# A decoder layer in 18 passes on 8 cores: 24 residual additions moved from VectorE to Pool, and new places in pass 16

## The chip, the cores and the metric

One Trainium2 chip, all 8 cores, one launch. The cores run the same program on different data (four cores for each of the two sequences); they exchange nothing while they run. The metric is the device time in microseconds of the slowest core. Engines are named as in the profile: PE (TensorE), ACT (ScalarE), DVE (VectorE), POOL (GpSimd, "Pool" below), SP (SyncE, which only issues transfers here).

## The reference

One layer of a hybrid decoder: a half-step SwiGLU network, a mixer (a gated linear recurrence beside attention in a sliding window), and a second half-step SwiGLU network. Each is wrapped in two normalizations and added to its input:

```python
x = x + 0.5 * rms_norm(swiglu(rms_norm(x, ffn1_pre_g), ffn1_w_gu, ffn1_w_down), ffn1_post_g)
y = hybrid_mixer(rms_norm(x, mix_pre_g), ...)
x = x + rms_norm(y, mix_post_g)
x = x + 0.5 * rms_norm(swiglu(rms_norm(x, ffn2_pre_g), ffn2_w_gu, ffn2_w_down), ffn2_post_g)
```

x is (2, 8192, 1024) in float32, the inner width of the SwiGLU is 2816. The additions `x + ...` are what the change moves, for some tiles.

## The kernel before, in words

Each core works on tiles of 512 tokens. A tile is held as 8 chunks (m = 0 to 7) of 128 partitions x 512 float32. X[0] and X[1] hold two tiles of x in turn, y holds the output of a SwiGLU, ycat holds that of the mixer. The program has 18 SwiGLU steps s = 0 to 17; a pass of the schedule is one step: 22 pieces `gu` (gate and up projections, 16 matmuls each, L572 and L578), then 8 pieces `down` (22 matmuls each, L602). Steps 13 to 17 finish the core's own tiles, i = 0 to 4, through mixer and second SwiGLU; for i = 3 and 4 the mixer's output projection (`op`, L558) comes at the end of passes 15 and 16 and feeds the very next SwiGLU step. Pass 16 takes some 200 us.

All engines run in program order, and wait for each other with semaphores. The order is written out by hand: the table PLACES gives each side piece a place in its pass (0 to 21 is beside `gu` j, 22 to 29 beside `down` m; a negative one lies in the pass before), `schedule()` sorts the pieces by place, and each engine emits its part of each piece in that one order. A number in the table thus moves a piece past others on every engine that has a part in it.

Between two passes lies a joint. At joint 15/16 the order is: 8 `op` pieces; `fin o` (a sum of squares over the partitions by TensorE, L618, then Ln and Exp on ScalarE, L807 and L810, giving rs_o); 8 times `or` on VectorE (`or_`, L1127 and L1131: mo = mo * gain * rs_o, then X = X + mo); `sq f`, 8 squares of X on ScalarE (L794); `fin f` (L618, L807, L810, giving rs_n); `nr f`, 8 products on VectorE (L1019) that make hnf, the input of the next pass; `gu`. In the same stretch come the 8 `yr` of step 15 (L979 and L982: y = y * gain * rs_y, then X = X + y on the other tile), whose sum goes to the recurrence by `sq mx`, `fin mx` and `nr mx`. TensorE also has `down` 7 of pass 15 there, behind `fin o`, so it works while the first `or` run. Joint 16/17 is alike, with no `down` behind `fin o` and no `yr` in it before `gu` of pass 17. In each of these pairs the product and the addition are two VectorE instructions, and the second waits for the first.

VectorE's pair in `or_`:

```python
                ve.scalar_tensor_tensor(out=mo[:, m, :], in0=mo[:, m, :], scalar=vec[:, g:g + 1], in1=rs_o[:],
                                        op0=ALU.mult, op1=ALU.mult).then_inc(*S["dn2"](i, m))
                ve.wait_ge(*S["dn2"][i, m])
                xt = X[(13 + i) % 2]
                ve.tensor_tensor(out=xt[:, m, :], in0=xt[:, m, :], in1=mo[:, m, :], op=ALU.add).then_inc(*S["ob"](i, m))
```

Pool computes nothing before the change. It issues transfers: the weights of steps 13 to 15, picked with an index (L1186), and gathers of saved tiles (`hg` L1247 and L1249, `hl` L1263, `zg` L1280). SP issues all other transfers: weights (L1328), the stores of X (`zst`, L1384 and L1386), of hnm (`hst`, L1392 and L1394) and of the recurrence's h (`hs`, L1400).

Of the kernel before, what the change touches and what calls it, by code (L numbers as in the profile page):

```python
# [131 lines left out]
        "yr": [-1.44, -1.14, -1.04, -0.44, -0.04, .16, .36, .76], "zst": [-0.64, 6.27, 6.92, 26.66], "sq mx": [.02,  # L132
        .4, .47, .97, 1.15, 1.15, 1.53, 1.63], "fin mx": [1.77], "nr mx": [1.09, 1.51, 1.92, 1.93], "hst": [1.81],
# [189 lines left out]

SIGNALS = """gate up dhalf down yq ysq yend side sig gmul act lny rsy lno rso rs hn ya yb xls xcb at m1 m2 mt cv ix im hin
scan hst yc osq oq mx ngm esd ex ese den rec pn dn2 ob c8a c8d nsk zero""".split()
DMA_SIGNALS = (["c_vec", "c_idn", "c_wg", "c_mask", "c_tab", "xcp", "g_hn", "g_hp", "g_h", "g_z", "hnst", "tlst",
# [13 lines left out]
def emit(nc, known):  # L340
# [35 lines left out]
    with contextlib.ExitStack() as stack:  # L376
# [357 lines left out]
        def scalar(ac):  # L734
# [7 lines left out]
            def down(s, m):  # L742
                ac.wait_ge(*S["down"][s, m])
                bank = ps[down_turn[s, m] % 4]
                if s >= 2:
                    ac.wait_ge(*S["yb"][s - 1 if s > 2 else 0, m])
                if M0 <= s < M0 + 3:
                    ac.wait_ge(*S["ob"][s - M0, m])
                ac.activation(out=y_of(s, m), in_=bank[:], func=AF.Copy)  # L749
                if s < 2:  # L750
                    if m:
                        ac.wait_ge(*S["yq"][s, m - 1])
                elif m >= 2:
# [21 lines left out]
            def sq(kind, t, m):  # L775
                if m == 0 and (kind, t) in FIN_BEFORE:
                    ac.wait_ge(*S["side"][("fin",) + FIN_BEFORE[kind, t]])
                if kind == "f":
                    src = x_of(t)[:, m, :]
                    if t <= M0:  # L780
                        ac.wait_ge(*S["xld%d%d" % (t % 2, m if t > 1 else m // 4 * 4)][t])
                    else:
                        ac.wait_ge(*S["ob"][t - 13, m])
                elif kind == "mx":
                    src = x_of(t)[:, m, :]
                    ac.wait_ge(*S["yb"][t, m])
                elif kind == "ln":
                    src = ycat[:, m, :]
                    ac.wait_ge(*S["yc"][t, m])
                else:  # L790
                    src = ycat[:, 4 + m, :]
                    ac.wait_ge(*freed("pv", t, 3))
                    ac.wait_ge(*freed("pv", t, 2))
                ac.activation(out=sqn[m][:], in_=src, func=AF.Square).then_inc(*S["osq"](kind, t, m))  # L794
# [114 lines left out]
            def pv(i, qb):  # L909
# [49 lines left out]
        def vector(ve):  # L959
# [14 lines left out]
            def yr(s, m):  # L974
                g = SET_COL[SETS[s]]
                if m == 0:
                    ve.wait_ge(*S["rsy"][s])
                xt, ym, rs = x_of(s)[:, m, :], y_of(s, m), rs_o if s == 1 else rs_y
                ve.scalar_tensor_tensor(out=ym, in0=ym, scalar=gh[:, g + m:g + m + 1], in1=rs[:],  # L979
                                        op0=ALU.mult, op1=ALU.mult).then_inc(*S["ya"](s, m))  # L980
                ve.wait_ge(*S["ya"][s, m])
                ve.tensor_tensor(out=xt, in0=xt, in1=ym, op=ALU.add).then_inc(*S["yb"](s, m))  # L982
# [137 lines left out]
            def or_(i, m):  # L1120
                if m == 0:
# [44 lines left out]
        def gpsimd(po):  # L1166
# [85 lines left out]
            def hl(i):  # L1252
# [8 lines left out]
                if i > 3:  # L1261
                    po.wait_ge(*S["ob"][i - 1, 7])
                po.indirect_dma_start(out=ycat[:, 0:4, :].rearrange("p a b -> p (a b)"), out_offset=None,  # L1263
                                      in_=h_save[0:rows, :], in_offset=col).then_inc(*S["g_h"](i))

            def zg(i):
# [11 lines left out]
                if i == 0:  # L1278
# [13 lines left out]
            for u in range(1, NSLOT):  # L1292
                cast_load(u)
            po.dma_start(out=wgb[:].rearrange("p a b -> p (a b)"), in_=wg_d[:, :]).then_inc(*S["c_wg"]("wgb"))
            po.wait_ge(*S["c_tab"]["table"])
            does = {"gu": gu, "down": down, "lp": lp, "gp": gp, "q": q, "k": k_, "v": v, "op": op, "hg": hg, "hl": hl, "zg": zg,
                    "xcopy": xcopy}
# [9 lines left out]
        def sync(sp):  # L1307
# [69 lines left out]
            def zst(t, q):  # L1377

                sp.wait_ge(*S["yb"][t, 2 * q + 1])
                src = X[t % 2][:, 2 * q:2 * q + 2, :].rearrange("p a b -> p (a b)")  # L1380
# [157 lines left out]
```

## Time and profile before

| what | value |
|---|---|
| median of 3 runs | 2657.71 us (2657.13 to 2657.95) |
| the profiled execution | 2661.17 us |
| its span, slowest core (core 7) | 2659.6 us |
| spans of the 8 cores | 2647.3 to 2659.6 us |
| PE busy | 2552.4 us, 96% |
| DVE busy | 1543.6 us, 58% |
| ACT busy | 1443.3 us, 54% |
| POOL busy | 212.2 us, 8%, 262 instructions |
| mean granted TensorE clock | 0.984 to 0.987 of full speed |

The profile follows one execution on its slowest core. Its own time, 2661.17 us, is 3.46 us above the median of the runs. Busy time is summed over the whole span; the change touches two joints of some 20 us and the pass between them, so stretches are read one by one below. Times in rows are microseconds from the start of the span.

### The profile page before, as it was taken

The page shows a single profiled execution, that of the slowest core. Times are in us where ns is not written, and L with a number is a line of the kernel's source. Part 1 is how long each engine was busy: PE and PEld are TensorE (multiplying, and loading weights), DVE is VectorE, ACT ScalarE, POOL GpSimd, SP SyncE. Part 2 cuts the span into 40 slices and gives each one's busy share as a digit, 9 for nine tenths or more (in the row PEclk, how much of TensorE's full clock was granted, in tenths as well). Part 3 has the DMA queues.
Part 4 walks back from the last instruction along what each step waited for, and adds up shares of the span by engine and source line. Part 5 has one row for each costly group of instructions (what it writes and reads, how often), then busy time and mean ns, then how long its engine had stood idle before and what let it go on. Part 6 is the DMA issues. An engine that isn't in the chain of part 4 may idle for free.

```text
span 2659.6 us, 41726 instructions; the slowest of 8 cores (2647.3 to 2659.6 us)
## 1 busy us (share of the span) xinstructions
PE 2552.4 (96%) x12120; PEld 1151.0 (43%) x12120; DVE 1543.6 (58%) x2468; ACT 1443.3 (54%) x2421; POOL 212.2 (8%) x262
## 2 busy tenths in 40 slices
PE   6999999999999999999999999999999999899797
PEld 2444444444444444444444444444444444344343
DVE  3430776464646565656565765776855767477352
ACT  3122585546454646373737675785774757566421
POOL 1110000000000000000000000001222322000000
PEclk9999999999999999999999999999999999899898
DMA  9987567776867676868787666656556575364444
GB/s 209 170 147 142 144 162 193 175 186 172 201 164 203 173 211 170 215 174 231 191 248 197 209 187 178 205 152 185 170 171 227 172 229 162 117 210 142 151 153 132
DMA packets 177243, 480.50 MB, mean 181 GB/s; under 512 B 27712, under 2 KB 36032, under 8 KB 173568
## 3 DMA queue, kind: packets, MB, share of 16 engines
q1 hardware_dynamic: 135072, 356.67, 44.3%
q0 software_dynamic: 41952, 121.16, 22.0%
q8 instruction: 107, 1.75, 0.3%
q14 instruction: 112, 0.92, 0.1%
HBM read 454.72 MB, written 93.06 MB: 206 GB/s over the span
## 4 chain that ended last, share of the span: by engine, by line
PE 87%; DVE 4%; DMA 3%; ACT 3%; issue 2%; DVEq 0%; ACTq 0%; POOL 0%; SPq 0%; POOLq 0%
PE ps L602 24%; PE ps L572 24%; PE ps L578 23%; PE ps L558 9%; PE ps L618 2%; DMA s_ring<-bd 2%; PE ps L590 1%; PE ps L633 1%; PE ps L681 1%; DMA s_ring<-bgu,s_table 1%; PE ps L691 1%; DVE s_y L979 1%; DVE s_X L982 1%; DMA s_ring<-wgu 0%; DVE s_ycat L1127 0%
## 5 line engine op out<-in xcount | busy, mean ns | idle before, releaser
L572 PE MATMUL ps<-s_hnf,s_ring 128*128 128x512 bf16 x3168 | 760.4, 382 | 22.9 <-DVE s_hnf L1019 9.4
L578 PE MATMUL ps<-s_hnf,s_ring 128*128 128x512 bf16 x3168 | 753.4, 381 | 0.0
L602 PE MATMUL ps<-s_act,s_ring 128*128 128x512 bf16 x2992 | 668.5, 380 | 6.4 <-DMA s_ring<-bd 5.3
L740 ACT ACTIVATE s_sg<-ps 128x512 f32<-128x512 f32 x396 | 235.6, 595 | 520.0 <-PE ps L572 514.5
L965 DVE SCALAR_TENSOR_TENSOR s_sg<-s_sg,ps 128x512 f32<-128x512 f32 x396 | 271.1, 685 | 408.3 <-ACT s_sg L740 407.7
L572 PEld LDWEIGHTS ps<-s_hnf,s_ring 128*128 128x128 bf16 x3168 | 307.2, 98 | 405.3 <-issue 53.4
L578 PEld LDWEIGHTS ps<-s_hnf,s_ring 128*128 128x128 bf16 x3168 | 311.3, 98 | 377.1 <-issue 6.9
L602 PEld LDWEIGHTS ps<-s_act,s_ring 128*128 128x128 bf16 x2992 | 291.0, 98 | 361.3 <-issue 16.5
L971 DVE TENSOR_TENSOR s_act<-ps,s_sg 128x512 bf16<-128x512 f32 x374 | 258.7, 692 | 73.8 <-PE ps L578 48.0
L558 PE MATMUL ps<-s_hnm,s_ring 128*128 128x512 bf16 x832 | 194.7, 381 | 5.9 <-DVE s_hnm L1019 3.7
L794 ACT ACTIVATE s_sqn<-s_X 128x512 bf16<-128x512 f32 x256 | 155.3, 624 | 62.8 <-DVE s_X L982 45.1
L749 ACT ACTIVATE s_y<-ps 128x512 f32<-128x512 f32 x136 | 80.2, 590 | 178.0 <-PE ps L602 174.7
L1019 DVE SCALAR_TENSOR_TENSOR s_hnf<-s_X,s_vec,s_rs_n 128x512 bf16<-128x512 f32 x136 | 93.3, 746 | 142.7 <-ACT s_rs_n L810 142.1
L979 DVE SCALAR_TENSOR_TENSOR s_y<-s_y,s_gh,s_rs_y 128x512 f32<-128x512 f32 x136 | 101.3, 745 | 71.8 <-ACT s_rs_y L773 71.8
L558 PEld LDWEIGHTS ps<-s_hnm,s_ring 128*128 128x128 bf16 x832 | 81.0, 98 | 105.6 <-issue 10.5
L816 ACT ACTIVATE s_xl<-ps 128x512 f32<-128x512 f32 x64 | 38.1, 596 | 153.8 <-DVE s_xl L1026 124.9
L618 PE MATMUL ps<-s_sqn,s_ones 128*128 128x512 bf16 x328 | 86.4, 391 | 30.4 <-ACT s_sqn L794 28.9
L740 ACT ACT_TABLE_LOAD x70 | 89.8, 1283 | 33.5 <-PE ps L572 32.5
L1034 DVE SCALAR_TENSOR_TENSOR s_xc<-s_xl,s_vec,s_xc 128x512 f32<-128x512 f32 x128 | 96.1, 751 | 12.1 <-DVE s_xc L1034 0.5
L982 DVE TENSOR_TENSOR s_X<-s_X,s_y 128x512 f32<-128x512 f32 x128 | 88.6, 692 | 14.7 <-DVE s_y L979 1.8
L1072 DVE TENSOR_TENSOR_SCAN s_hseq<-s_a_t,s_hsin,s_i_t 128x512 f32<-128x512 f32 x64 | 82.2, 1284 | 17.0 <-DMA h_save<-s_hseq 8.3
L1186 POOL DMA_INDIRECT s_ring<-bgu,s_table x66 | 65.7, 995 | 298.3 <-PE ps L578 157.1
(164 smaller groups left out, 2192.2 us busy)
## 6 DMA issues: line engine op xcount, KB each, us to landing
s_ring<-bgu SPq DMA_DIRECT2D x286, 512.0 KB
s_ring<-bd SPq DMA_DIRECT2D x208, 352.0 KB
s_ring<-bwin SPq DMA_DIRECT2D x114, 256.0 KB
s_X<-xs SPq DMA_DIRECT2D x80, 256.0 KB, 4.6
z_save<-s_X SPq DMA_DIRECT2D x32, 512.0 KB, 5.4
s_ring<-wgu POOLq DMA_DIRECT2D x22, 512.0 KB
bgu<-s_ring SPq DMA_DIRECT2D x22, 512.0 KB, 7.7
bgu<-wgu POOLq DMA_DIRECT2D x22, 512.0 KB, 9.3
```

The source lines that it names most:

```text
L558: ins = pe.matmul(bank[:, 0:rhs.shape[2]], lhsT=slot(key)[:, kk * 128:(kk + 1) * 128], rhs=rhs[:, kk, :], start=(kk == 0), stop=(kk == 7))
L572: ins = pe.matmul(bg[:], lhsT=w[:, kk * 256:kk * 256 + 128], rhs=hnf[s % 2][:, kk, :], start=(kk == 0), stop=(kk == 7))
L578: ins = pe.matmul(bu[:], lhsT=w[:, kk * 256 + 128:kk * 256 + 256], rhs=hnf[s % 2][:, kk, :], start=(kk == 0), stop=(kk == 7))
L602: ins = pe.matmul(bank[:], lhsT=w[:, kk % HJ * 128:(kk % HJ + 1) * 128], rhs=act_of(s, kk), start=(kk == 0), stop=(kk == NJ - 1))
L618: ins = pe.matmul(bank[:], lhsT=ones[:], rhs=sqn[kk][:], start=(kk == 0), stop=(kk == n - 1))
L740: ac.activation(out=sg[n % 2][:], in_=ps[2 * (n % 2)][:], func=AF.Tanh, scale=0.5).then_inc(*S["sig"](s, j))
L794: ac.activation(out=sqn[m][:], in_=src, func=AF.Square).then_inc(*S["osq"](kind, t, m))
L965: ve.scalar_tensor_tensor(out=sg[n][:], in0=sg[n][:], scalar=1.0, in1=ps[2 * n][:], op0=ALU.add, op1=ALU.mult).then_inc(*S["gmul"](s, j))
L971: ve.tensor_tensor(out=act_of(s, j), in0=ps[2 * n + 1][:], in1=sg[n][:], op=ALU.mult).then_inc(*S["act"](s, j))
L979: ve.scalar_tensor_tensor(out=ym, in0=ym, scalar=gh[:, g + m:g + m + 1], in1=rs[:], op0=ALU.mult, op1=ALU.mult).then_inc(*S["ya"](s, m))
L982: ve.tensor_tensor(out=xt, in0=xt, in1=ym, op=ALU.add).then_inc(*S["yb"](s, m))
L1034: ve.scalar_tensor_tensor(out=x_c[:], in0=xl[:, c, kk:kk + NT], scalar=cw(c, kk), in1=x_c[:], op0=ALU.mult, op1=ALU.add).then_inc(*S["cv"] ...
```

## The change

The addition of 24 of the residual pairs moves from VectorE to Pool: those of `yr` for step 15 (8), and of `or` for i = 3 and i = 4 (8 each). VectorE keeps their products. Pool gets two pieces, `yr` and `or`, in the common order; each waits for VectorE's product of its chunk. What read the sum (ScalarE's squares and copies, SP's stores, Pool's gather `hl`) now waits on new semaphores, ybp and obp. All other residual pairs stay on VectorE. In PLACES, only the table of pass 16 is new.

```diff
+        def z_added(t, m):
+            return S["ybp" if t == 15 else "yb"][t, m]
+
+        def mix_added(i, m):
+            return S["obp" if i >= 3 else "ob"][i, m]
...
@@ vector, yr
                 ve.scalar_tensor_tensor(out=ym, in0=ym, scalar=gh[:, g + m:g + m + 1], in1=rs[:],
                                         op0=ALU.mult, op1=ALU.mult).then_inc(*S["ya"](s, m))
+                if s == 15:
+                    return
                 ve.wait_ge(*S["ya"][s, m])
                 ve.tensor_tensor(out=xt, in0=xt, in1=ym, op=ALU.add).then_inc(*S["yb"](s, m))
...
@@ vector, or_
                                         op0=ALU.mult, op1=ALU.mult).then_inc(*S["dn2"](i, m))
+                if i >= 3:
+                    return
                 ve.wait_ge(*S["dn2"][i, m])
...
@@ gpsimd
+            def yr(s, m):
+                if s == 15:
+                    xt = x_of(s)[:, m, :]
+                    po.wait_ge(*S["ya"][s, m])
+                    po.tensor_tensor(out=xt, in0=xt, in1=y_of(s, m), op=ALU.add).then_inc(*S["ybp"](s, m))
+
+            def or_(i, m):
+                if i >= 3:
+                    xt = X[(13 + i) % 2][:, m, :]
+                    po.wait_ge(*S["dn2"][i, m])
+                    po.tensor_tensor(out=xt, in0=xt, in1=mixed(i)[:, m, :], op=ALU.add).then_inc(*S["obp"](i, m))
...
@@ PLACES, pass 16
-        "yr": [-1.44, -1.14, -1.04, -0.44, -0.04, .16, .36, .76], "zst": [-0.64, 6.27, 6.92, 26.66], "sq mx": [.02,
+        "yr": [-1.34, -1.14, -0.94, -0.74, -0.34, -0.14, .06, .46], "zst": [1.07, 1.57, 3.27, 6.27], "sq mx": [-0.43,
...
-        14.74], "ls": [7.29, 8.72, 11.58, 15.91], "hs": [8.19, 9.16, 12.76, 15.61], "yend": [-1.66], "yn": [-1.55],
-        "hg": [-2.51], "q": [9.49, 10.25, 11.15, 11.25], "k": [11.28], "v": [15.05], "hl": [15.06], "sc": [11.69,
+        15.54], "ls": [7.39, 9.22, 12.78, 16.71], "hs": [8.23, 9.8, 13.66, 17.74], "yend": [-1.76], "yn": [-1.75],
+        "hg": [4.4], "q": [9.89, 10.45, 11.55, 11.65], "k": [9.49], "v": [13.35], "hl": [14.22], "sc": [11.69, 12.31,
```

On VectorE, the program of before at joint 15/16, from the last products that feed `op` to the first pair of pass 16 (of each run of alternating pairs the first is shown: 8 of `or`, then 3 of `yr`, and 2 of `yr` after hnf):

```order
L1019 SCALAR_TENSOR_TENSOR s_hnm<-s_ycat,s_vec,s_rs_o 128x512 x4
L1127 SCALAR_TENSOR_TENSOR s_ycat<-s_ycat,s_vec,s_rs_o 128x512
L1131 TENSOR_TENSOR s_X<-s_X,s_ycat 128x512
...
L979 SCALAR_TENSOR_TENSOR s_y<-s_y,s_gh,s_rs_y 128x512
L982 TENSOR_TENSOR s_X<-s_X,s_y 128x512
...
L1019 SCALAR_TENSOR_TENSOR s_hnf<-s_X,s_vec,s_rs_n 128x512 x8
```

The same place in the changed program:

```order
L1029 SCALAR_TENSOR_TENSOR s_hnm<-s_ycat,s_vec,s_rs_o 128x512 x4
L1137 SCALAR_TENSOR_TENSOR s_ycat<-s_ycat,s_vec,s_rs_o 128x512 x8
L987 SCALAR_TENSOR_TENSOR s_y<-s_y,s_gh,s_rs_y 128x512 x4
L1029 SCALAR_TENSOR_TENSOR s_hnf<-s_X,s_vec,s_rs_n 128x512 x8
L987 SCALAR_TENSOR_TENSOR s_y<-s_y,s_gh,s_rs_y 128x512 x2
L973 SCALAR_TENSOR_TENSOR s_sg<-s_sg,ps 128x512
L979 TENSOR_TENSOR s_act<-ps,s_sg 128x512
L987 SCALAR_TENSOR_TENSOR s_y<-s_y,s_gh,s_rs_y 128x512 x2
```

VectorE has 22 instructions between the last hnm and hnf before, and 12 now; one product of `yr` more lies ahead of hnf (4 instead of 3).

On Pool, the end of its program before (the first row is the last load of weights that it issues, for step 15):

```order
L1186 DMA s_ring<-bd_1,s_table 128x1408
L1247 DMA s_hnf<-hn_save,s_table 128x4096
L1249 DMA s_hnp<-tail_save,s_table 128x1024
L1263 DMA s_ycat<-h_save,s_table 128x2048
L1280 DMA s_X<-z_save,s_table 128x4096
```

And now:

```order
L1198 DMA s_ring<-bd_1,s_table 128x1408
L1306 TENSOR_TENSOR s_X<-s_X,s_ycat 128x512 x8
L1300 TENSOR_TENSOR s_X<-s_X,s_y 128x512 x8
L1259 DMA s_hnf<-hn_save,s_table 128x4096
L1261 DMA s_hnp<-tail_save,s_table 128x1024
L1275 DMA s_ycat<-h_save,s_table 128x2048
L1292 DMA s_X<-z_save,s_table 128x4096
L1306 TENSOR_TENSOR s_X<-s_X,s_ycat 128x512 x8
```

The 16 additions of joint 15/16 stand behind Pool's last load of weights and ahead of its gathers for i = 4; the 8 of joint 16/17 stand last.

## Rows read from the trace of the kernel before

**Rows 1.** The page: busy time by engine; shares of the chain that ended last.

```profile
PE 2552.4 (96%) x12120; PEld 1151.0 (43%) x12120; DVE 1543.6 (58%) x2468; ACT 1443.3 (54%) x2421; POOL 212.2 (8%) x262
...
PE 87%; DVE 4%; DMA 3%; ACT 3%; issue 2%; DVEq 0%; ACTq 0%; POOL 0%; SPq 0%; POOLq 0%
```

**Rows 2.** Busy time in three stretches: joint 15/16, inside pass 16, joint 16/17.

```profile
core 7: us, PE busy (x) PEld busy (x) DVE busy (x) ACT busy (x) POOL busy (x), PEclk, DMA share, GB/s
2299.50:2322.00 22.50, 11.83 (x33) 3.23 (x32) 20.95 (x31) 8.20 (x14) 0.00 (x0) 0.70 0.26 89
2332.00:2486.00 154.00, 149.00 (x782) 68.84 (x782) 96.90 (x165) 94.85 (x188) 3.86 (x4) 1.00 0.59 180
2504.30:2525.50 21.20, 9.17 (x17) 1.79 (x18) 16.31 (x24) 6.35 (x10) 0.00 (x0) 0.55 0.01 4
```

**Rows 3.** Timeline of VectorE at joint 15/16: start us, duration us, operation.

```profile
2299.56 0.75 DVE L1127 SCALAR_TENSOR_TENSOR s_ycat<-s_ycat,s_vec,s_rs_o 128x512 f32<-128x512 f32 x1 [17.75 <-ACT s_rs_o L810]
2300.42 0.69 DVE L1131 TENSOR_TENSOR s_X<-s_X,s_ycat 128x512 f32<-128x512 f32 x1
...
2310.62 0.69 DVE L1131 TENSOR_TENSOR s_X<-s_X,s_ycat 128x512 f32<-128x512 f32 x1
2311.23 0.74 DVE L979 SCALAR_TENSOR_TENSOR s_y<-s_y,s_gh,s_rs_y 128x512 f32<-128x512 f32 x1
...
2315.35 0.69 DVE L982 TENSOR_TENSOR s_X<-s_X,s_y 128x512 f32<-128x512 f32 x1
2315.96 5.38 DVE L1019 SCALAR_TENSOR_TENSOR s_hnf<-s_X,s_vec,s_rs_n 128x512 bf16<-128x512 f32 x8
```

**Rows 4.** Timeline of ScalarE at joint 15/16.

```profile
2298.69 0.63 ACT L810 ACTIVATE s_rs_o<-s_rs_o 128x512 f32<-128x512 f32 x1
...
2312.92 0.69 ACT L807 ACTIVATE s_rs_n<-ps,s_epsb 128x512 f32<-128x512 f32 x1 [0.88 <-PE ps L618]
2313.70 0.63 ACT L810 ACTIVATE s_rs_n<-s_rs_n 128x512 f32<-128x512 f32 x1
```

**Rows 5.** Timeline of TensorE at joint 15/16.

```profile
2316.85 5.22 PE L572 MATMUL ps<-s_hnf,s_ring 128*128 128x512 bf16 x8 [4.09 <-DVE s_hnf L1019]
...
2331.66 0.38 PE L618 MATMUL ps<-s_sqn,s_ones 128*128 128x512 bf16 x1 [1.07 <-ACT s_sqn L794]
```

**Rows 6.** Timeline of VectorE at joint 16/17.

```profile
2504.35 0.75 DVE L1127 SCALAR_TENSOR_TENSOR s_ycat<-s_ycat,s_vec,s_rs_o 128x512 f32<-128x512 f32 x1 [21.57 <-ACT s_rs_o L810]
...
2515.41 0.69 DVE L1131 TENSOR_TENSOR s_X<-s_X,s_ycat 128x512 f32<-128x512 f32 x1
2519.56 5.39 DVE L1019 SCALAR_TENSOR_TENSOR s_hnf<-s_X,s_vec,s_rs_n 128x512 bf16<-128x512 f32 x8 [3.46 <-ACT s_rs_n L810]
```

**Rows 7.** Timeline of TensorE at joint 16/17.

```profile
2520.46 5.22 PE L572 MATMUL ps<-s_hnf,s_ring 128*128 128x512 bf16 x8 [2.90 <-DVE s_hnf L1019]
```

**Rows 8.** Groups by line, the page and Pool's own: busy us, mean ns.

```profile
L982 DVE TENSOR_TENSOR s_X<-s_X,s_y 128x512 f32<-128x512 f32 x128 | 88.6, 692 | 14.7 <-DVE s_y L979 1.8
L1072 DVE TENSOR_TENSOR_SCAN s_hseq<-s_a_t,s_hsin,s_i_t 128x512 f32<-128x512 f32 x64 | 82.2, 1284 | 17.0 <-DMA h_save<-s_hseq 8.3
L1186 POOL DMA_INDIRECT s_ring<-bgu,s_table x66 | 65.7, 995 | 298.3 <-PE ps L578 157.1 <-PE ps L558 59.5 <-PE ps L602 58.0
L335 POOL MEMSET const-float32-1.0<- 128x1 f32 x1 | 0.1, 102 | 0.0
```

**Rows 9.** Timeline of Pool before joint 15/16: its last transfer of weights.

```profile
2291.73 0.94 POOL L1186 DMA_INDIRECT s_ring<-bd,s_table  x1 [0.78 <-issue]
```

**Rows 10.** Pass 16: last store of h, its gather, the first use; a gather's landing.

```profile
2411.17 0.32 SPq L1400 DMA_DIRECT2D h_save<-s_hseq  x1
2415.95 0.94 POOL L1263 DMA_INDIRECT s_ycat<-h_save,s_table  x1 [67.46 <-DMA h_save<-s_hseq]
2435.07 0.68 DVE L1080 TENSOR_TENSOR s_ycat<-s_ycat,s_gl 128x512 f32<-128x512 f32 x1
s_hnf<-hn_save,s_table POOLq DMA_INDIRECT x1, 9.1
```

More of the change, by code:

```diff
@@ L131 @@
     16: {
-        "yr": [-1.44, -1.14, -1.04, -0.44, -0.04, .16, .36, .76], "zst": [-0.64, 6.27, 6.92, 26.66], "sq mx": [.02,
-        .4, .47, .97, 1.15, 1.15, 1.53, 1.63], "fin mx": [1.77], "nr mx": [1.09, 1.51, 1.92, 1.93], "hst": [1.81],
[12 rows of a table removed]
+        "yr": [-1.34, -1.14, -0.94, -0.74, -0.34, -0.14, .06, .46], "zst": [1.07, 1.57, 3.27, 6.27], "sq mx": [-0.43,
+        -0.28, -0, .57, .85, .85, 1.13, 1.43], "fin mx": [1.87], "nr mx": [1.09, 1.11, 1.12, 1.13], "hst": [4.01],
[12 rows of a table added]
     17: {
@@ L321, in __getitem__ @@
         return self.sem, self.known[event if isinstance(event, tuple) else (event,)] if self.known else self.by
-SIGNALS = """gate up dhalf down yq ysq yend side sig gmul act lny rsy lno rso rs hn ya yb xls xcb at m1 m2 mt cv ix im hin
-scan hst yc osq oq mx ngm esd ex ese den rec pn dn2 ob c8a c8d nsk zero""".split()
+SIGNALS = """gate up dhalf down yq ysq yend side sig gmul act lny rsy lno rso rs hn ya yb ybp xls xcb at m1 m2 mt cv ix im hin
+scan hst yc osq oq mx ngm esd ex ese den rec pn dn2 ob obp c8a c8d nsk zero""".split()
 DMA_SIGNALS = (["c_vec", "c_idn", "c_wg", "c_mask", "c_tab", "xcp", "g_hn", "g_hp", "g_h", "g_z", "hnst", "tlst",
@@ L745, in down @@
                 if s >= 2:
-                    ac.wait_ge(*S["yb"][s - 1 if s > 2 else 0, m])
+                    ac.wait_ge(*z_added(s - 1 if s > 2 else 0, m))
                 if M0 <= s < M0 + 3:
@@ L782, in sq @@
                     else:
-                        ac.wait_ge(*S["ob"][t - 13, m])
+                        ac.wait_ge(*mix_added(t - 13, m))
                 elif kind == "mx":
                     src = x_of(t)[:, m, :]
-                    ac.wait_ge(*S["yb"][t, m])
+                    ac.wait_ge(*z_added(t, m))
                 elif kind == "ln":
@@ L914, in pv @@
                 if qb == 0 and i > 3:
-                    ac.wait_ge(*S["ob"][i - 1, 7])
+                    ac.wait_ge(*mix_added(i - 1, 7))
                 ac.activation(out=ycat[:, 4:8, qb * 128:(qb + 1) * 128],
@@ L1261, in hl @@
                 if i > 3:
-                    po.wait_ge(*S["ob"][i - 1, 7])
+                    po.wait_ge(*mix_added(i - 1, 7))
                 po.indirect_dma_start(out=ycat[:, 0:4, :].rearrange("p a b -> p (a b)"), out_offset=None,
@@ L1295, in gpsimd @@
             po.wait_ge(*S["c_tab"]["table"])
-            does = {"gu": gu, "down": down, "lp": lp, "gp": gp, "q": q, "k": k_, "v": v, "op": op, "hg": hg, "hl": hl, "zg": zg,
+            does = {"gu": gu, "down": down, "lp": lp, "gp": gp, "q": q, "k": k_, "v": v, "op": op, "hg": hg, "hl": hl, "zg": zg, "yr": yr, "or": or_,
                     "xcopy": xcopy}
@@ L1377, in zst @@
             def zst(t, q):
-                sp.wait_ge(*S["yb"][t, 2 * q + 1])
+                sp.wait_ge(*z_added(t, 2 * q + 1))
                 src = X[t % 2][:, 2 * q:2 * q + 2, :].rearrange("p a b -> p (a b)")
```

20 rows, old and new, of the table PLACES are left out of this document.

## The prediction

> **What bounds the kernel.** I read the page first, then the stretches, then the timelines. TensorE is busy 96% of the span, and 87% of the chain that ended last is its own [rows 1]. So a change on other engines counts only where TensorE waits. The stretches show where: inside pass 16 TensorE works 149.00 of 154 us, while at the joints it works 11.83 of 22.5 us and 9.17 of 21.2 us, partly at a lower granted clock (0.70 and 0.55) [rows 2]. VectorE is busy 20.95 us of the first 22.5 [rows 2]. The reader should see in its timeline why: rs_o is ready at 2299.3 [rows 4], then eight products and eight additions alternate, from 2299.56 to the last addition's end at 2310.62 + 0.69 = 2311.31, which is 11.75 us, or 1.46 us a pair [rows 3]. ScalarE squares each sum, TensorE adds the squares up, rs_n is ready at 2313.70 + 0.63 = 2314.33 [rows 4]. VectorE is not free then: three `yr` pairs stand ahead, and hnf starts at 2315.96 [rows 3], 1.6 us after it could. Its eight products take 5.38 us, 0.67 each, back to back [rows 3]; TensorE's first matmuls go in step with them, after 4.09 us of waiting [rows 5]. Joint 16/17 is the same chain without `yr`: again 11.75 us from 2504.35 to 2516.10, and hnf at 2519.56, 3.46 us later [rows 6]; TensorE starts at 2520.46 [rows 7].
>
> **What is removed.** 24 additions of 0.69 us leave VectorE [rows 8], 16 of them inside the two chains of 11.75 us. The three of `yr` ahead of hnf go too, so its start no longer waits for them.
>
> **What is added.** 24 additions on Pool. Nothing in the trace shows their price: Pool has 262 instructions [rows 1], all transfers but four fills. Bounds from the nearest rows: as fast as VectorE's, 0.69 us, below; above, twice that, 1.38, if Pool took its two inputs one after the other. Between lie Pool's own indexed transfer, 0.995, and the slowest operation on 128x512 float32, the scan at 1.284 [rows 8]. I take the middle of these two, 1.14 us: an addition has to stream two tiles, which the transfer hasn't, and has no carried state, which the scan has.
>
> The Trainium skill has a price (GPSIMD Engine Reference, "Performance versus the Vector engine"): an addition over 2048 columns takes 1.96 times as long on GpSimd as on VectorE. By that ratio my 0.69 becomes an estimate of 1.36 us, and the sum below would be about +10 us; no run here shows it yet.
>
> The second unknown is whether Pool's additions run beside VectorE's products. Each product (L1127, L979, L1019) reads two full float32 tiles from SBUF, and so does each addition, often of the same tile, in the same microseconds. No row shows the two engines computing together, so both ends are bounds: full overlap, or taking turns. I take turns for the forecast, since here both engines stream two operands for all of the 11.75 us and there is no row in which two engines do that at full speed (ScalarE's squares beside VectorE read one).
>
> That is also what the Trainium skill says (SBUF — State Buffer, "Who interferes with whom"): a VectorE instruction with two inputs in SBUF and a GpSimd instruction that reads SBUF exclude each other for a whole instruction. It speaks against this change; the trace of before cannot test it.
>
> **The sum, taking turns.** Joint 16/17: 8 products of 0.67 and 8 additions of 1.14 in turn are 14.5 us against 11.75: **+2.7**. Joint 15/16: VectorE runs one product ahead, into `yr`, so the last `or` addition ends 14.5 + 0.7 = 15.2 us after 2299.56, at 2314.7; rs_n is ready 3.1 us later (2311.31 to 2314.4 before), at 2317.8. By then there still lie three `yr` products, four `yr` additions and eight hnf products. If VectorE is always first, hnf ends at 2317.8 + 5.4 = 2323.2; if Pool is, at 2314.7 + 3 x 0.67 + 4 x 1.14 + 5.4 = 2326.7. The middle is 2325.0, against 2321.3 before [rows 3]: **+3.7**. Together **+6.4 us**. The other four `yr` products and additions fall under gate and up of the first two `gu`: `fin mx` ended at 2332.0, 1.07 us late [rows 5]; the last addition would end near 2325 + 4 x 1.81 = 2332.2, the square and matmul at 2333, and TensorE gets there 3.7 us later as well. Nothing more.
>
> **Edits costed at nothing.** Pool's additions wait behind its weight loads, but the last is issued at 2291.73 [rows 9], 8 us before the first product. The gather `hg` moves behind 16 additions and behind the later `hst` (place 4.01): hnm is stored some 5 us later, and its first reader sits at place 9.49, some 20 us after that; a gather takes 9.1 us to land [rows 10]. The last store of h moves from place 15.61 to 17.74, behind `gu` 17: from 2411.17 to about 2416.5. Its gather, 2415.95 before, comes at about 2421, lands at about 2430, and is first read at 2435.07 [rows 10]: 5 us of cover remain. The stores of X come earlier than before or wait for an addition that ends before them. The other new places of pass 16 permute pieces beside TensorE's steady work; TensorE has only 5.0 us idle there [rows 2], so they can give little, and I bound them by -2 and +3 us around nothing. `fin la` moves from ahead of `down` 6 to behind it; its eight hnm are then ready when the first `op` starts, within half a microsecond.
>
> The profiled execution took 2661.17 us, 3.5 above the median of the runs, 2657.71. From its own time the forecast is 2667.6; from the median, **2664.1 us**.
>
> **Rivals.**
> 1. *Side by side* (the other side). Pool starts an addition while VectorE goes on. Then a joint takes 0.85 + 8 x 1.14 = 10.0 us instead of 11.75, -1.8, and joint 15/16 also gets back the 1.6 us in which hnf waited: -5.1 in all, 2652.6 us. At 1.38 us an addition it is 2656.4, at 0.69 it would be 2645.4. For it: ScalarE's squares and VectorE's work share tiles without delay. Against it: those squares read one tile. It decides itself at one point: if an addition costs less than about 1.37 us and doesn't block, the joints get shorter.
> 2. *Turns, but a cheap or a dear addition.* At 1.0 us: +1.6 and +2.3, 2661.6. At 1.38: +4.7 and +6.0, 2668.4. For the upper end stands that Pool's sequencer also has to see a semaphore for each addition.
> 3. *Pass 16 pays*. h comes too late: if its gather lands after 2435, VectorE stops at the product with gelu (L1080), and behind it, in order, the last gate products and scores. Price: what exceeds the 5 us of cover, some 3 us, on top of the case it meets. Against: the cover.
> 4. *The change doesn't act*: the sums are on the chain in any case, so this has no weight; a time within 1 us of before would need the price to cancel.
>
> **The numbers.** A run of this kernel can tell 0.2% from no change, 5.3 us: faster is below 2652.4, slower above 2663.0. Turns get 0.55: their sum passes 5.3 us from 1.08 us an addition on, so 0.37 is slower and 0.18 within. Side by side gets 0.35: at 1.14 its -5.1 lies just inside, with the places of pass 16 on either side, so 0.14 is faster and 0.21 within. The rest, 0.10 (pass 16 pays or gives), splits into 0.03 faster, 0.04 within, 0.03 slower. Faster 0.17, same 0.43, slower 0.40. The forecast is the likeliest mechanism's time, though it passes the bound by 1.1 us only. The range runs from side by side at 1.05 us (-2.5 and -4.1), 2651, to turns at 1.38 us, 2668.5 rounded up. The likeliest case alone has 2660 to 2669.
>
> **What would show it.** In the profile after, Pool's additions (L1306, L1300): start to start 1.14 us alone. If turns hold, VectorE's products L1137 are no longer 0.67 apart, or show waits or stretched durations, and the first to the last addition's end at joint 16/17 is about 14.5 us; side by side, the products take 5.4 us together and the joint is 10 us. hnf of pass 16 starts right behind rs_n if nothing blocks. TensorE's busy share in pass 16 tells whether the places matter. The prediction is wrong if the joints shorten, or if they lengthen while VectorE's products run undisturbed (then Pool's own price is the cause).

## The result, and the profile after

The changed kernel takes 2666.94 us (median), the kernel before 2657.49 us on the same chip: ratio 1.0036, 95% interval 1.0024 to 1.0048, so 9.45 us slower. The profiled execution took 2667.84 us with a span of 2666.3 us on core 6.

First the page and three kinds of stretches of the kernel after, core 6, which answer to [rows 1, 2]: the first line is joint 15/16, the next two lie inside pass 16, the last is joint 16/17.

```profile
PE 2553.5 (96%) x12120; PEld 1151.7 (43%) x12120; DVE 1545.0 (58%) x2444; ACT 1443.9 (54%) x2421; POOL 251.3 (9%) x286
```

```profile
core 6: us, PE busy (x) PEld busy (x) DVE busy (x) ACT busy (x) POOL busy (x), PEclk, DMA share, GB/s
2296.20:2321.80 25.60, 12.18 (x31) 2.92 (x29) 25.55 (x21) 9.37 (x16) 20.03 (x12) 0.62 0.11 34
2418.00:2424.00 6.00, 3.29 (x21) 1.25 (x19) 5.48 (x10) 2.70 (x7) 1.89 (x2) 0.84 0.60 185
2424.00:2430.00 6.00, 6.00 (x24) 2.38 (x23) 5.24 (x10) 2.39 (x11) 0.00 (x0) 0.59 0.98 378
2508.00:2530.80 22.80, 8.79 (x15) 1.56 (x15) 16.83 (x16) 6.35 (x10) 12.89 (x8) 0.56 0.00 0
```

VectorE has 24 instructions fewer and is yet busy longer: at joint 15/16 it works 25.55 of 25.60 us. Its timeline and Pool's, core 6, the same stretch and then joint 16/17 (rows of several instructions: start, time from the first one's start to the last one's end, number), beside [rows 3, 6]:

```profile
2296.25 11.46 DVE L1137 SCALAR_TENSOR_TENSOR s_ycat<-s_ycat,s_vec,s_rs_o 128x512 f32<-128x512 f32 x8 [17.75 <-ACT s_rs_o L818]
2307.63 6.76 DVE L987 SCALAR_TENSOR_TENSOR s_y<-s_y,s_gh,s_rs_y 128x512 f32<-128x512 f32 x4
2314.32 7.39 DVE L1029 SCALAR_TENSOR_TENSOR s_hnf<-s_X,s_vec,s_rs_n 128x512 bf16<-128x512 f32 x8
...
2508.06 11.44 DVE L1137 SCALAR_TENSOR_TENSOR s_ycat<-s_ycat,s_vec,s_rs_o 128x512 f32<-128x512 f32 x8 [17.75 <-ACT s_rs_o L818]
2525.30 5.39 DVE L1029 SCALAR_TENSOR_TENSOR s_hnf<-s_X,s_vec,s_rs_n 128x512 bf16<-128x512 f32 x8 [5.80 <-ACT s_rs_n L818]
```

```profile
2297.15 13.34 POOL L1306 TENSOR_TENSOR s_X<-s_X,s_ycat 128x512 f32<-128x512 f32 x8 [7.79 <-DVE s_ycat L1137]
2310.46 6.72 POOL L1300 TENSOR_TENSOR s_X<-s_X,s_y 128x512 f32<-128x512 f32 x4
...
2508.96 12.89 POOL L1306 TENSOR_TENSOR s_X<-s_X,s_ycat 128x512 f32<-128x512 f32 x8 [86.16 <-DVE s_ycat L1137]
```

Eight products that were 0.67 us apart in hnf [rows 3] now take 11.46 us. ScalarE's squares show the beat of the sums at joint 16/17, and the price of the last one, when VectorE has no product left:

```profile
2519.04 0.63 ACT L802 ACTIVATE s_sqn<-s_X 128x512 bf16<-128x512 f32 x1 [1.04 <-POOL s_X L1306]
2520.71 0.63 ACT L802 ACTIVATE s_sqn<-s_X 128x512 bf16<-128x512 f32 x1 [1.04 <-POOL s_X L1306]
2521.94 0.63 ACT L802 ACTIVATE s_sqn<-s_X 128x512 bf16<-128x512 f32 x1 [0.59 <-POOL s_X L1306]
```

A product and an addition together take 1.67 us, the last addition alone 1.23 us.

The cores reach joint 15/16 up to 15 us apart, by passes that the change doesn't touch, so spans compare badly. The table gives three sections of the path instead, means over the eight cores: from the first product of joint 15/16 to the end of hnf; from there to the first product of joint 16/17 (pass 16); from there to the end of hnf. In the joints the cores differ by 0.03 us at most. The stretches in brackets are first product to last addition. What follows hnf of joint 16/17 takes 135.3 us before and 135.5 after. Each row is one execution. How much pass 16 varies from one to the next: e4 below runs the kernel before unchanged up to its end and has 182.35 us there, and e2 and e3, which differ only at joint 16/17, have 183.86 and 183.30, with a fall of the granted clock on three cores and on one. Differences of half a microsecond in that column say nothing.

| kernel | joint 15/16 | pass 16 | joint 16/17 | sum |
|---|---|---|---|---|
| before | 21.78 (11.75) | 182.51 | 20.60 (11.75) | 224.9 |
| after | 25.46 (14.24) | 185.78 | 22.62 (13.78) | 233.9 |
| e1_places_only | 23.24 (11.75) | 184.90 | 20.60 (11.75) | 228.7 |
| e2_pool_only | 24.00 (14.25) | 183.86 | 22.62 (13.78) | 230.5 |
| e3_one_sbuf_input | 24.00 (14.25) | 183.30 | 19.58 (10.73) | 226.9 |
| e5_psum_everywhere | 19.54 (10.75) | 184.40 | 19.58 (10.73) | 223.5 |
| e6_after_tr2_behind_pv0 | 25.45 (14.24) | 183.84 | 22.62 (13.78) | 231.9 |
| e7_before_tr2_ahead | 21.78 (11.75) | 183.24 | 20.60 (11.75) | 225.6 |
| e8_split_additions | 18.57 (8.37) | 182.30 | 17.21 (8.37) | 218.1 |
| e9_after_mixer3_earlier | 25.45 (14.24) | 186.49 | 22.63 (13.78) | 234.6 |
| e10_after_both | 25.45 (14.24) | 185.75 | 22.62 (13.78) | 233.8 |
| e11_no_pool_in_mixer_sums | 20.01 (10.17) | 184.52 | 19.02 (10.17) | 223.6 |
| e12_y_products_at_once | 18.56 (8.37) | 181.07 | 17.21 (8.36) | 216.8 |

The change adds +3.7, +3.3 and +2.0, 9.0 us of the 9.45. The middle one had been costed at nothing (within -2 to +3).

### The profile page after: what moved, and what is told of

It is laid out like the page before. It is cut to its first block, busy times and chain, and to the rows that moved or that the text cites. A ratio compares the mean times of both kernels' runs of the same rounds, so it can differ in the third digit from the quotient of the medians.

```text
span 2666.3 us, 41726 instructions; the slowest of 8 cores (2655.7 to 2666.3 us)
## 1 busy us (share of the span) xinstructions
PE 2553.5 (96%) x12120; PEld 1151.7 (43%) x12120; DVE 1545.0 (58%) x2444; ACT 1443.9 (54%) x2421; POOL 251.3 (9%) x286
## 4 chain that ended last, share of the span: by engine, by line
PE 87%; DVE 4%; DMA 3%; ACT 3%; issue 2%; POOL 0%; DVEq 0%; POOLq 0%; ACTq 0%; SPq 0%
PE ps L610 24%; PE ps L580 24%; PE ps L586 23%; PE ps L566 9%; PE ps L626 2%; DMA s_ring<-bd 2%; PE ps L598 1%; PE ps L641 1%; PE ps L689 1%; DVE s_y L987 1%; DVE s_hnf L1029 1%; PE ps L699 1%; DMA s_X<-xs 1%; DVE s_ycat L1137 0%; DVE s_hnm L1029 0%
## 5 line engine op out<-in xcount | busy, mean ns | idle before, releaser
L973 DVE SCALAR_TENSOR_TENSOR s_sg<-s_sg,ps 128x512 f32<-128x512 f32 x396 | 271.1, 685 | 405.6 <-ACT s_sg L748 405.0
L992 DVE TENSOR_TENSOR s_X<-s_X,s_y 128x512 f32<-128x512 f32 x120 | 83.1, 692 | 13.5 <-DVE s_y L987 1.4
```

Of the source, the lines that this page charges most:

```text
L973: ve.scalar_tensor_tensor(out=sg[n][:], in0=sg[n][:], scalar=1.0, in1=ps[2 * n][:], op0=ALU.add, op1=ALU.mult).then_inc(*S["gmul"](s, j))
```

## Experiments

**The two halves of the change.** The first kernel takes from the diff only the numbers of pass 16, the second everything but them (only `hg` keeps its new place):

```diff
 e1_places_only (against before):            e2_pool_only (against after):
-    16: {"yr": [-1.44, -1.14, -1.04, ...    -    16: {"yr": [-1.34, -1.14, -0.94, ...
+    16: {"yr": [-1.34, -1.14, -0.94, ...    +    16: {"yr": [-1.44, -1.14, -1.04, ..., "hg": [4.4], ...
```

> The kernel before with the new places of pass 16 and nothing else; all additions stay on VectorE. My theory (a third of the loss is pass 16's own): the distance from rs_o of joint 15/16 to rs_o of joint 16/17 grows by about 3.7 us, with TensorE waiting longer around the scores and probabilities of pass 16 and a stretch there at a lower granted clock; both joints keep their 11.75 us; total about +3.7 us, 2661.2 us. Rival (the Pool additions cause all of it, the places only permute hidden work): no change, within 1.5 us of 2657.5, no stretch of lower clock inside pass 16.

> The changed kernel with the old places of pass 16 (only the gather of hn stays at its new place, since it must not stand ahead of the additions that it depends on). My theory: joints as in the changed kernel, 15/16 +3.7 us and 16/17 +2.0 us, and pass 16 as before: about +5.7 us, 2663.2 us. Rival (the places were fitted to the Pool additions, and the old ones with Pool additions are worse still): over 2667 us. Rival (all is Pool): 2667.

Measured, as the ratio to the kernel before with its 95% interval: e1 1.0009 (0.9999 to 1.0019), e2 1.0021 (1.0010 to 1.0031). The time of e1, +2.4 us by its ratio, is not clear of noise; its sections are what shows its cost. By the table e1 is +3.8, e2 +5.6; their sum is the change's 9.0 within half a us. (Of e2's pass 16, 1.35 us over before, three cores with 185 us make the most, again with a fall of the clock, at another place; the rest take 183.0 to 183.2.) Two things in e1 were not expected. Joint 15/16 is 1.46 us longer although its additions are untouched: the new numbers put a fourth `yr` pair ahead of hnf (place -0.74, before -0.44), a pair costs 1.46 us [rows 3], and VectorE is what hnf waits for. In the kernel after, the fourth product costs the same: 25.46 against 24.00 in e2. And pass 16 splits the cores: core 1 passes in 182.16 us, the others in 185.0 to 185.6. Both kinds have the same stop; stretches of core 1 and, below, of core 6 of e1, from the same work on:

```profile
core 1: us, PE busy (x) PEld busy (x) DVE busy (x) ACT busy (x) POOL busy (x), PEclk, DMA share, GB/s
2403.00:2409.00 6.00, 3.54 (x23) 1.52 (x21) 5.41 (x9) 2.88 (x5) 1.51 (x2) 1.00 0.43 111
2409.00:2411.00 2.00, 1.94 (x10) 0.93 (x11) 1.69 (x6) 2.00 (x8) 0.37 (x1) 1.00 0.91 356
2411.00:2416.00 5.00, 5.00 (x31) 2.50 (x29) 4.34 (x8) 1.36 (x5) 0.00 (x0) 1.00 1.02 405
```

```profile
core 6: us, PE busy (x) PEld busy (x) DVE busy (x) ACT busy (x) POOL busy (x), PEclk, DMA share, GB/s
2412.00:2418.00 6.00, 3.67 (x24) 1.53 (x22) 5.40 (x10) 2.88 (x5) 0.94 (x1) 0.93 0.60 130
2418.00:2420.00 2.00, 1.81 (x6) 0.60 (x7) 1.70 (x5) 2.00 (x9) 0.94 (x1) 0.50 0.60 160
2420.00:2425.00 5.00, 5.00 (x19) 2.00 (x18) 4.33 (x8) 1.39 (x5) 0.00 (x0) 0.60 0.95 349
```

TensorE idles 2.3 to 2.5 of 6 us in both. On core 1 the granted clock stays at 1.00 (2.4 GHz) and 31 matmuls fit into the last 5 us; on core 6 it falls to 0.50 (1.2 GHz) and there are 19. So the stop itself is nearly free here: core 1 has it and passes as fast as the cores of before. The fall behind it costs 2.9 to 3.4 us. In the kernel after all eight cores fall there: six pass in 186.1 to 186.4 us, cores 0 and 2, whose fall is half as long, in 184.3 and 184.4. In the kernel before none does, and the cores pass in 181.8 to 183.2.

**What a Pool addition costs, and who disturbs it.**

```diff
 e4_prices (appended to before, each phase starting when the last has ended):
+    po.tensor_tensor(out=ycat[:, n, :], in0=ycat[:, n, :], in1=a_t[:], op=ALU.add)              # Pool
+    ve.scalar_tensor_tensor(out=y[:, m, :], in0=y[:, m, :], scalar=..., in1=i_t[:] or ps[0][:], ...)
+    ve.tensor_scalar(out=y[:, m, :], in0=y[:, m, :], scalar1=..., op0=ALU.mult)
+    ac.activation(out=sqn[n % 8][:], in_=i_t[:], func=AF.Square)
+    ve.tensor_tensor(out=y[:, m, :], in0=y[:, m, :], in1=i_t[:], op=ALU.add)
```

> The kernel before, with a series of 128x512 float32 operations on dead tiles appended behind its last addition (outputs unchanged, the time is longer by the series). In turn: 8 Pool additions alone; 8 VectorE products of two SBUF tiles alone; both together; Pool additions beside VectorE products that read one tile from PSUM; beside VectorE scalings with one SBUF input; beside ScalarE squares; 8 VectorE additions alone; Pool and VectorE additions together. My theory (a Pool addition costs about 1.22 us, and only a VectorE instruction with two SBUF inputs shuts it out): 1.21 to 1.26 us a Pool addition alone, beside PSUM products, beside scalings and beside squares; 0.67 us a product alone; about 1.7 to 1.9 us a pair when both run with two SBUF inputs. Rival (an addition on Pool costs 1.6 us by itself, VectorE has no part in it): 1.6 us or more alone. Rival (any VectorE work slows it): over 1.4 us beside PSUM products or scalings too.

Timelines of Pool and of VectorE behind the end of before, core 0 (L450 Pool additions; L462 products, with i_t in SBUF or ps in PSUM; L459 scalings; L457 additions):

```profile
2654.86 9.78 POOL L450 TENSOR_TENSOR s_ycat<-s_ycat,s_a_t 128x512 f32<-128x512 f32 x8 [177.62 <-DVE s_X L1017]
2670.34 12.94 POOL L450 TENSOR_TENSOR s_ycat<-s_ycat,s_a_t 128x512 f32<-128x512 f32 x8 [5.70 <-DVE s_y L462]
2686.68 9.82 POOL L450 TENSOR_TENSOR s_ycat<-s_ycat,s_a_t 128x512 f32<-128x512 f32 x8 [3.40 <-DVE s_y L462]
2700.11 11.08 POOL L450 TENSOR_TENSOR s_ycat<-s_ycat,s_a_t 128x512 f32<-128x512 f32 x8 [3.61 <-DVE s_y L462]
2716.43 9.82 POOL L450 TENSOR_TENSOR s_ycat<-s_ycat,s_a_t 128x512 f32<-128x512 f32 x8 [5.24 <-DVE s_y L459]
2732.52 13.46 POOL L450 TENSOR_TENSOR s_ycat<-s_ycat,s_a_t 128x512 f32<-128x512 f32 x8 [6.28 <-DVE s_y L457]
```

```profile
2664.74 5.39 DVE L462 SCALAR_TENSOR_TENSOR s_y<-s_y,s_vec,s_i_t 128x512 f32<-128x512 f32 x8 [10.04 <-POOL s_ycat L450]
2670.31 16.17 DVE L462 SCALAR_TENSOR_TENSOR s_y<-s_y,s_vec,s_i_t 128x512 f32<-128x512 f32 x12 [0.17 <-DVE s_y L462]
2686.65 13.26 DVE L462 SCALAR_TENSOR_TENSOR s_y<-s_y,s_vec,ps 128x512 f32<-128x512 f32 x20 [0.17 <-DVE s_y L462]
2700.08 16.14 DVE L459 TENSOR_SCALAR s_y<-s_y,s_vec 128x512 f32<-128x512 f32 x20 [0.18 <-DVE s_y L462]
2727.35 4.91 DVE L457 TENSOR_TENSOR s_y<-s_y,s_i_t 128x512 f32<-128x512 f32 x8 [11.13 <-ACT s_sqn L469]
```

Alone a Pool addition takes 9.78 / 8 = 1.22 us, twice VectorE's 4.91 / 8 = 0.61. Beside products with one PSUM input it takes 1.23, beside ScalarE's squares 1.23: no effect; the PSUM products take 0.66. Beside products or additions with two SBUF inputs it takes 1.62 and 1.68 on the mean of eight, and VectorE is held to the same beat: its first eight products beside Pool take 13.4 of the 16.17 us, its last four, when Pool is done, are 0.66 apart again. Beside scalings with one SBUF input it takes 1.39: I had expected 1.22 there. VectorE pays far more: its first eight scalings start 1.4 us apart (2700.08 to 2711.39), its last 12, behind Pool's last addition, 0.40 apart. So these scalings take turns with Pool too.

**The same inside the kernel.** e3 gives the products of joint 16/17 a PSUM input; e5 does so for those of both joints, hnf and `yr` of joint 15/16 too.

```diff
 e3 and e5 (against e2_pool_only):
+RS_PSUM = {("o", 4)}                              # e5: also ("o", 3), ("f", 16), and ps[7] for rs_y of step 15
-    ac.activation(out=rs[:], in_=rs[:], func=AF.Exp, scale=-0.5)
+    ac.activation(out=rs_at(kind, t)[:], in_=rs[:], func=AF.Exp, scale=-0.5)     # a PSUM bank if in RS_PSUM
-    ... in1=rs_o[:] ...
+    ... in1=rs_at("o", i)[:] ...
```

> As e2_pool_only, but at joint 16/17 ScalarE writes its rs_o into a PSUM bank, so that VectorE's eight products there read one full tile from SBUF and one from PSUM. My theory (turns are taken because both engines stream two full tiles from SBUF): the products come 0.62 to 0.67 us apart, Pool's additions take their own price, 1.21 to 1.26 us, joint 16/17 is about 0.7 + 8 x 1.25 = 10.7 us from first product to last addition instead of 13.8, total 3 us under e2_pool_only; joint 15/16 unchanged. Rival (an addition on Pool takes 1.67 us whatever VectorE does): joint 16/17 stays at 13.8 us, the total within 0.5 us of e2_pool_only.

> As e3_one_sbuf_input, with the rs of fin o 3, fin f 16 and of step 15's yr in PSUM banks too, so that no product of either joint reads two tiles from SBUF. My theory: joint 15/16 from first product to the end of hnf falls from 25.5 us to about 19 us (21.8 before), joint 16/17 to 10.7 us (11.75 before); total about 2657.5 - 2.7 - 1.1 = 2653.7 us, faster than both kernels. Rival (Pool's additions cost 1.67 us whatever VectorE does): 2663, like e2_pool_only.

Joint 16/17 of e3, core 6, VectorE and Pool:

```profile
2502.17 5.36 DVE L1147 SCALAR_TENSOR_TENSOR s_ycat<-s_ycat,s_vec,ps 128x512 f32<-128x512 f32 x8 [21.28 <-ACT ps L828]
```

```profile
2503.07 9.84 POOL L1316 TENSOR_TENSOR s_X<-s_X,s_ycat 128x512 f32<-128x512 f32 x8 [25.26 <-DVE s_ycat L1147]
```

The turns are gone: the products take 5.36 us together, the additions 1.23 each, first product to last addition 10.73 us as expected. One operand's place decides it. e3 came out at 1.0010 (0.9999 to 1.0021), e5 at 1.0000 (0.9989 to 1.0010): the 3.8 us under before that I had expected of e5 did not come. e5's joints nearly reach what was forecast (19.5 and 19.6 us, -2.2 and -1.0 against before), but seven of its cores take 184.4 to 184.8 us for pass 16 and one 183.0: behind the wait of 2.06 us for hnm the granted clock falls on the seven. Before has 1.95 to 2.04 us of waiting there and no fall.

**Which place makes the stop?** e6, e7 and e9 ran once each, so only their sections count. In the kernel after, TensorE does tr 2 ahead of pv 0, before behind it. Timeline, core 6 after:

```profile
2418.88 0.61 PE L699 MATMUL ps<-s_ident,s_pr 128*128 128x128 bf16 x8 [0.38 <-DVE s_pr L1126]
2420.86 0.72 PE L711 MATMUL ps<-s_pT,s_vtok 128*64 128x512 bf16 x4 [1.38 <-DVE s_sm L1103]
2421.51 0.39 PE L689 MATMUL ps<-s_kT,s_qT 64*128 64x256 bf16 x2
2422.85 0.58 PE L689 MATMUL ps<-s_kT,s_qT 64*128 64x256 bf16 x2 [0.94 <-ACT s_pT L914]
```

pv 0 (L711) needs the bank that VectorE's sc 4 (L1103) still reads; the next scores need tr 2's bank, which ScalarE empties only behind pv 0.

```diff
 e6 (against after):   - "tr": [14.56, 15.83, 18.26, ...    + "tr": [14.56, 15.83, 18.48, ...
 e7 (against before):  - "pv": [18.27, ...                  + "pv": [18.37, ...
 e9 (against after):   lg 3 14.34, ix 3 15.54, lm 3 16.71, ls 3 16.71  ->  13.74, 14.74, 14.88, 15.91
 e10 (against after):  e6 and e9 together
```

> The changed kernel with one number of pass 16 changed: the transposes tr 2 stand behind pv 0 (18.48 for 18.26), as they did before. My theory (with tr 2 ahead, pv 0 needs a PSUM bank that VectorE has not read yet, TensorE stands for some 2.5 us in four, and the granted clock falls behind that): no wait of 1.38 us, no fall of the clock inside pass 16, and from the end of hnf to the first product of joint 16/17 182.5 to 183 us instead of 186.2; the joints as in the changed kernel. Rival (the late scan and nm 2 on VectorE are the cause whatever TensorE's order): still over 185 us.

> The kernel before with one number of pass 16 changed: pv 0 stands behind tr 2 (18.37 for 18.27), as in the changed kernel. My theory: TensorE waits about 1 to 1.4 us at pv 0 and again about 0.9 us at the scores behind it; where the clock falls behind that, the distance from hnf to the first product of joint 16/17 is 185 us and more instead of 182.5, where it doesn't, within 0.5 us of before. Rival (the swap costs nothing by itself, VectorE's later scan is needed too): no wait, 182.5 us on all cores.

e6 halves the fall, no more: 183.84 us. A single wait of 1.72 us is left at tr 2, again for VectorE's sc 4. The swap alone in the kernel before (e7) adds 0.7 us on the mean, hardly more than the scatter, and no core falls: the wait for tr 2's bank is there on all cores (0.95 us), the expected one of 1 to 1.4 us at pv 0 is not. So the order of TensorE seemed to be one part of it, and a late VectorE the other.

> The changed kernel with four numbers of pass 16 put back: the last quarter of the mixer (lg 3, ix 3, lm 3, ls 3) at its old places, about one gu earlier; tr 2 stays ahead of pv 0. My theory (TensorE's stop there has two causes: VectorE's scan, nm 2 and scores sc 4 come too late, and tr 2 ahead of pv 0; either alone leaves a shorter stop): a stop under 2 us and the clock falls on some cores or none; from the end of hnf to the first product of joint 16/17 182.5 to 184 us (186.2 in the changed kernel). Rival (the late scan is not a cause): 186 us.

> The changed kernel with both undone: mixer quarter 3 at its old places and tr 2 behind pv 0. My theory: no stop of over 1 us around the scores sc 4, no fall of the clock inside pass 16, 182 to 183 us between hnf and the first product of joint 16/17; joints as in the changed kernel (25.5 us to the end of hnf, 22.6 us at 16/17), so 3.7 us under the changed kernel, 2663.2 us. Rival (the loss lies in other places of pass 16): 184 us or more on most cores, 2665 us and more.

That theory fell: 186.49 us in e9, 185.75 in e10. With the mixer's last quarter at its old places another stop comes 2.4 us earlier, 96.8 us behind hnf against 99.2 for the wait of 1.38 us in the kernel after (core 1 of e10):

```profile
2415.95 0.61 PE L689 MATMUL ps<-s_kT,s_qT 64*128 64x256 bf16 x4
...
2418.37 2.19 PE L580 MATMUL ps<-s_hnf,s_ring 128*128 128x512 bf16 x5 [1.81 <-DVE s_sg L973]
```

VectorE does sc 3 and its maximum ahead of the gate product (L973) for which TensorE now waits, and the clock falls on five of eight cores. All eight need 185.5 to 185.9 us, those without a fall too. There the loss is waiting alone: TensorE stands 10.4 us of the pass on core 0, which has no fall, 9.0 on core 1, which has one, and 7.8 on core 1 of before. So a fall is not always dear, and 3 us can be lost without one. e10 measured 1.0036 (1.0021 to 1.0051), as the change itself. Which of the other places cost the rest, I have not isolated; e2 shows only that the old ones together don't.

**A version that beats both.** e8 avoids the turns by time as well: Pool does three mixer additions beside the eight PSUM products, VectorE the other five when Pool is done. e11 is e8 with all eight on VectorE. e12 is e8 with the last `yr` products right behind hnf.

```diff
 e8 (against e5; e11: 0 for 3):
+    if i >= 3:
+        for n in range(3, 8 if m == 7 else 0):
+            ve.wait_ge(*S["dn2"][i, n])
+            ve.tensor_tensor(out=xt[:, n, :], in0=xt[:, n, :], in1=mo[:, n, :], op=ALU.add)...
+        return
-    "yr": [-1.44, -1.14, -1.04, -0.44, -0.04, .16, .36, .76]
+    "yr": [-1.44, -1.14, -1.04, -0.94, -0.84, .16, .36, .46]       # e12: ..., -0.84, -0.44, -0.34, -0.24]
```

> As e5_psum_everywhere, but of the eight additions of each mixer residual Pool does three, beside VectorE's eight products (one PSUM input each), and VectorE does the other five behind its products, when Pool is idle; five yr products stand ahead of hnf. My theory: products end 5.0 us after the first one starts, the last addition 8.3 us after it (11.75 before, 10.75 in e5_psum_everywhere); hnf of joint 15/16 ends about 17 to 18 us after the first product (21.8 before), that of joint 16/17 about 17.2 us (20.6 before): -4 and -3.4 us, and +2 where the clock falls behind the wait for hnm as in e5_psum_everywhere; total 2650 to 2652 us on the scale of 2657.5. Rival (VectorE's additions wait in a row for something else, or Pool still slows them): a joint over 10 us, no gain over e5_psum_everywhere.

> As e8_split_additions, but VectorE does all eight additions of a mixer residual, behind its eight products (one PSUM input each); Pool only the y additions. My theory (no turns, two instructions of VectorE an element): 8 x 0.63 + 8 x 0.61 = about 9.9 to 10.1 us from the first product to the last addition, against 8.4 in e8_split_additions and 11.75 before; hnf of joint 15/16 ends about 20.3 us after the first product, that of joint 16/17 18.8 us; total 2 to 3.5 us over e8_split_additions, still 3 us under before. Rival (the additions were never the limit, the waits between product and addition were): within 0.5 us of e8_split_additions.

> As e8_split_additions, with the last three yr products of step 15 directly behind hnf (places -0.44, -0.34, -0.24 for .16, .36, .46), so that Pool's last three y additions start about 5 us earlier. My theory (behind the joint TensorE waits 0.84 us for the last square of fin mx and then 1.9 us for hnm, both of which hang on Pool's last y addition): these waits shrink by 1.5 to 2.5 us together, from the end of hnf to the first product of joint 16/17 180 to 181 us instead of 182.4, total 1.5 to 2 us under e8_split_additions. Rival (hnm waits for its own chain, rs_n and eight products, whenever the sums are ready): within 0.5 us of e8_split_additions.

Measured: e8 0.9974 (0.9964 to 0.9984), e11 0.9998 (0.9987 to 1.0009), e12 0.9959 (0.9938 to 0.9981). VectorE at joint 15/16 of e8, core 0:

```profile
2286.22 5.36 DVE L1150 SCALAR_TENSOR_TENSOR s_ycat<-s_ycat,s_vec,ps 128x512 f32<-128x512 f32 x8 [17.73 <-ACT ps L830]
2291.49 3.09 DVE L1156 TENSOR_TENSOR s_X<-s_X,s_ycat 128x512 f32<-128x512 f32 x5
2294.87 3.38 DVE L1000 SCALAR_TENSOR_TENSOR s_y<-s_y,s_gh,ps 128x512 f32<-128x512 f32 x5 [0.29 <-ACT ps L793]
2299.42 5.36 DVE L1042 SCALAR_TENSOR_TENSOR s_hnf<-s_X,s_vec,ps 128x512 bf16<-128x512 f32 x8 [1.17 <-ACT ps L830]
```

The sums are done 8.37 us after the first product, as expected. hnf ends after 18.6 us, over the 17 to 18 expected, since rs_n comes late (1.17 us of waiting): ScalarE makes rs_y in the middle of the squares. e11 confirms its joint (10.17 us), but not its total: by the table it is 5.5 us over e8, where 2 to 3.5 were expected. The joints give 3.3 of them; pass 16 gives the other 2.2, with a fall of the clock on all eight cores, where e8 has none. Why the clock falls in e5 and e11 and not in e8, no run isolates. In e12 the wait for the last square is gone, that for hnm (2.17 us on core 0) stays, so only 1.2 of the 1.5 to 2 us came.

## Why the prediction was right and where it failed

- **What bounds the kernel**: right for the joints, where TensorE waited. In pass 16 the rows of before showed a TensorE that hardly waits; that said nothing about what a new stop would cost.
- **Price of an addition**: 1.14 taken, 1.22 measured alone, inside 0.69 to 1.38. The Trainium skill (GPSIMD Engine Reference, "Performance versus the Vector engine") has 1.96 for Pool's time over VectorE's; the runs show 1.22 / 0.61 = 2.0. My estimate of 1.36 by it was too high because I multiplied the duration (0.69); by the distance from start to start (0.61) it is an estimate of 1.20.
- **Turns**: right, shown by e3 and e4. But a pair takes 1.67 us, and turns without any overlap would be 0.67 + 1.22 = 1.89; 0.2 us of each pair overlap, in which part of the two instructions no run shows. The two errors, a price 0.08 too low and an overlap left out, have opposite signs, and the pair was forecast at 1.81.
- **Joint 16/17**: +2.7 forecast, +2.02 measured. 0.90 + 7 x 1.67 + 1.23 = 13.8 us: the pair was sized too dear, and no product disturbs the last addition.
- **Joint 15/16**: +3.7 forecast, +3.68 measured, by luck: its terms are off in both directions. The last addition came after 14.24 us, not 15.2; hnf took 7.39 us, not 5.4, in turns with the y additions; and 1.46 of the 3.68 us come with the fourth `yr` product ahead of hnf, a place in the table that I had booked under Pool.
- **The places of pass 16**: the step that failed. "they can give little, and I bound them by -2 and +3 us around nothing"; measured +3.3 us. I looked for what a stop costs while TensorE stands, and left out the clock: 2.7 us of standing in six was followed by a stretch at 1.2 GHz, in which fewer matmuls fit (in e1 19 in 5 us on core 6, 31 on core 1). The part on the pass said "The other new places of pass 16 permute pieces beside TensorE's steady work"; they don't stay beside it. That the places cause the loss is shown (e1); which of them, beyond the order of tr 2 and pv 0, stays open (e10).
- **Rivals**: side by side is refuted for two SBUF inputs and is what happens with one in PSUM (10.73 us; 10.0 were worked out at 1.14, and at the measured 1.22 it is 10.6). The late gather of h didn't pay: its first reader waits for ScalarE's gelu.

```profile
2437.46 0.69 DVE L1090 TENSOR_TENSOR s_ycat<-s_ycat,s_gl 128x512 f32<-128x512 f32 x1 [2.87 <-ACT s_gl L871]
```

The forecast of 2664.1 was 2.8 us low, inside its range: +3.3 us are the places of pass 16, -0.7 the pair at joint 16/17, and the remaining 0.2 lies outside these sections.

## What to carry to other kernels

Before handing VectorE's work to Pool, look at what VectorE runs in the same microseconds: with two SBUF inputs on both sides the two take turns, and the pair is slower than VectorE alone doing both (1.67 against 1.46 us here). Put one VectorE operand in PSUM and give Pool only what fits beside that work: then Pool's three additions a joint shorten the two joints by 3.3 us (e8 against e11), where all 24 beside two SBUF inputs lengthen them by 4.2 (e2 against before). (The 6.8 us of e8 against e11's 1.3 hold 2.2 more, from a pass 16 in which e11's clock fell.) And ask of a reordering beside a busy TensorE where it makes it stop: in e1 the stop of 2.5 us was nearly free and the clock behind it cost 3; in e10 cores without a fall lost 3 us by waiting.

## What the runs showed of the hardware

- VectorE scalings with one SBUF input, next to Pool additions: Pool 1.39 us instead of 1.22, VectorE 1.40 from start to start instead of 0.40. The Trainium skill (SBUF — State Buffer, "Who interferes with whom") names this too: such scalings can enter a mode that uses the pair of ports shared with GpSimd. The trace agrees that they contend: they take turns, and a turn of both takes 1.40 us, 0.2 less than 1.22 + 0.40. Pool loses less than beside two inputs (0.2 us an addition against 0.45), VectorE as much (1.0 us an instruction).
- The same stop of TensorE led to a fall of the clock on one core and not on another (e1, cores 6 and 1), with 3 us between them.
